# Expert weights in 16 KB runs for w1 and w3, split 2048 columns at a time, with the low part written in place

### Which function is being tuned?

```python
def expert_block(args):
    xblk, e = args
    return (jax.nn.silu(xblk @ w1[e]) * (xblk @ w3[e])) @ w2[e]
...
out = jnp.zeros((T + 1, D), yb.dtype).at[buf_tok].add(yb * buf_w[:, None])
```

### Which lines change?

- `w1` and `w3` are viewed with row `8p + k` in partition `p`, so that a partition's 16 KB are one run in memory; before, they were eight rows of 2 KB, 128 rows apart. `w2` keeps its rows of 4 KB. To match, the transposes of x take every eighth column of the gathered rows, at a stride of 32 bytes.
- A split handles 128x2048 elements. `w_hi` has four buffers of 2048 columns (two pieces; before one), and VectorE writes the low part over the raw values in the slot itself. `w_lo` is gone.
- The next load of a slot waits for `w_used` of its piece, TensorE's last use, and no longer for VectorE's split.
- ScalarE takes all 1024 columns of a block's result out of PSUM in one instruction; VectorE takes none.
- Around blocks 0 and 1 the order on ScalarE and VectorE differs: the first halves of w1 and w3 are split ahead of x of block 0, and w1 of block 1 ahead of its x.
- The first three gathers take their indices straight from the table; before, each index column was copied first.

```diff
--- before.py
+++ after.py
@@ -216,11 +216,14 @@
     h2 = region3(32, 2, T)
     h2T = region3(80, 2, T)
     x_ring = region3(176, 2, D)
-    w_hi, w_lo = halves("w_hi", 144, 4, D), halves("w_lo", 160, 4, D)
+    WIDE = 2 * D
+    w_hi = halves("w_hi", 144, 4, WIDE)
     x_hi, x_lo = halves("x_hi", 128, 2, D), halves("x_lo", 136, 2, D)
     y_pair = region(0, 2 * NT * D).rearrange("p (i j d) -> p i j d", i=NT, j=2)
     m_slots = [region3(kb, KD, HALF) for kb in (32, 48, 0, 16, 64, 80)]
     m_slots2 = [region3(kb, KF, D) for kb in (32, 48, 0, 16, 64, 80)]
+    m_raw = [region3(kb, 2, WIDE) for kb in (32, 48, 0, 16, 64, 80)]
+    m_lo = [halves(f"m_lo{n}", kb, 2, WIDE) for n, kb in enumerate((32, 48, 0, 16, 64, 80))]
...
@@ -333,8 +336,8 @@
     win_v = w_in.rearrange("(k p) c -> p k c", p=P)
     wout_v = w_out.rearrange("(k p) c -> p k c", p=P)
     xt_v = x_t.rearrange("(k p) t -> p k t", p=P)
-    w1_v = w1.rearrange("e (k p) c -> e p k c", p=P)
-    w3_v = w3.rearrange("e (k p) c -> e p k c", p=P)
+    w1_v = w1.rearrange("e (p k) c -> e p k c", p=P)
+    w3_v = w3.rearrange("e (p k) c -> e p k c", p=P)
     w2_v = w2.rearrange("e (k p) c -> e p k c", p=P)
...
-    def quarter(piece, r):
-
-        return piece.rearrange("p a b -> p (a b)")[:, r * D:(r + 1) * D]
+    def every(row, n, k):
+
+        return row.rearrange("p (c n) -> p n c", n=n)[:, k, :]
...
-            sp.wait_ge(lo_ready, 4)
+            sp.wait_ge(w_used, 2)
             sp.dma_start(m_slots[0], w3_v[2]).then_inc(ld_m[0], 16)
-            sp.wait_ge(lo_ready, 8)
+            sp.wait_ge(w_used, 4)
             sp.dma_start(m_slots2[1], w2_v[1]).then_inc(ld_m[1], 16)
             with sp.Fori(0, (NE - 4) // 2) as i:
                 for odd in range(2):
                     b = 2 * i + (3 + odd)
                     s1, s3, s2 = (2, 3, 4) if odd == 0 else (5, 0, 1)
-                    q = 24 * i + 12 * (1 + odd)
-                    sp.wait_ge(lo_ready, q)
+                    q = 12 * i + 6 * (1 + odd)
+                    sp.wait_ge(w_used, q)
                     sp.dma_start(m_slots[s1], w1_v[b]).then_inc(ld_m[s1], 16)
-                    sp.wait_ge(lo_ready, q + 4)
+                    sp.wait_ge(w_used, q + 2)
                     sp.dma_start(m_slots[s3], w3_v[b]).then_inc(ld_m[s3], 16)
-                    sp.wait_ge(lo_ready, q + 8)
+                    sp.wait_ge(w_used, q + 4)
                     sp.dma_start(m_slots2[s2], w2_v[b - 1]).then_inc(ld_m[s2], 16)
             b = NE - 1
-            q = 12 * (b - 2)
-            sp.wait_ge(lo_ready, q)
...
-            sp.wait_ge(lo_ready, 12 * NE)
+            sp.wait_ge(w_used, 6 * NE)
...
@@ -544,23 +547,22 @@
                 pool.indirect_dma_start(y_rows, bass.IndirectOffsetOnAxis(ap=idx, axis=0), y_sb, None,
                                         bounds_check=2 * T - 1, oob_is_err=False).then_inc(s, 16)
 
-            def gather_block(b, q, ring_used=True):
-                if ring_used:
-                    pool.wait_ge(xg_tr, b - 1)
+            def gather_block(b, q):
+                pool.wait_ge(xg_tr, b - 1)
                 pool.tensor_copy(xidx[:, q:q + 1], ttab[:, bass.ds(b, 1)]).then_inc(xidx_ready, 1)
-                stand(pool, xidx_ready, b + 1)
+                stand(pool, xidx_ready, b - 2)
                 gather(xidx[:, q:q + 1], x_ring[:, q, :], ld_g[q])
 
             def scatter_block(b, q):
                 pool.wait_ge(y_act, b + 1)
-                pool.wait_ge(y_dve, b + 1)
                 pool.tensor_copy(sidx[:, q:q + 1], tbl[:, bass.ds(b, 1)]).then_inc(sidx_ready, 1)
                 stand(pool, sidx_ready, b + 1)
                 scatter(sidx[:, q:q + 1], y_sent[q])
 
-            gather_block(0, 0, ring_used=False)
-            gather_block(1, 1, ring_used=False)
-            gather_block(2, 0)
+            for b in range(3):
+                if b == 2:
+                    pool.wait_ge(xg_tr, 1)
+                gather(ttab[:, b:b + 1], x_ring[:, b % 2, :], ld_g[b % 2])
             with pool.Fori(0, (NE - 4) // 2) as i:
                 for odd in range(2):
                     gather_block(2 * i + (3 + odd), 1 - odd)
...
-            def w_high(n, piece, free=True):
-
-                for r in range(4):
-                    if free:
-                        act.wait_ge(w_used, n + (r - 3))
-                    act.activation(w_hi[:, r, :], quarter(piece, r), ACT.Copy).then_inc(hi_ready, 1)
+            def w_high(n, buf, s, r, free=True):
+
+                if free:
+                    act.wait_ge(w_used, n - 3)
+                act.activation(w_hi[:, buf, :], m_raw[s][:, r, :], ACT.Copy).then_inc(hi_ready, 1)
...
@@ -793,50 +794,56 @@
 
             def y_out(y_done):
                 act.wait_ge(w_used, y_done)
-                act.activation(y_sb[:, 0:HALF], ps[:, 3, :], ACT.Copy).then_inc(y_act, 1)
+                act.activation(y_sb, ps[:, 3:5, :].rearrange("p a b -> p (a b)"), ACT.Copy).then_inc(y_act, 1)
 
             act.wait_ge(ld_m[0], 16)
-            w_high(0, m_slots[0], free=False)
+            w_high(0, 0, 0, 0, free=False)
+            w_high(1, 1, 0, 1, free=False)
+            act.wait_ge(ld_m[1], 16)
+            w_high(2, 2, 1, 0, free=False)
             x_out(0, 0)
-            act.wait_ge(ld_m[1], 16)
-            w_high(4, m_slots[1])
-            silu_out(4)
+            w_high(3, 3, 1, 1, free=False)
+            silu_out(2)
+            act.wait_ge(ld_m[2], 16)
+            w_high(4, 0, 2, 0)
+            w_high(5, 1, 2, 1)
             x_out(1, 1)
-            act.wait_ge(ld_m[2], 16)
-            w_high(8, m_slots[2])
 
             def block_step(b, n, q, n3, n2, n1, sent, last=False):
 
                 s3, s2, s1 = (3, 4, 5) if q == 1 else (0, 1, 2)
                 act.wait_ge(ld_m[s3], n3)
-                w_high(n, m_slots[s3])
+                w_high(n, BUF[q], s3, 0)
                 if b is not first:
-                    act.wait_ge(w_used, n - 4)
+                    if sent is not None:
+                        act.wait_ge(y_sent[1 - q], sent)
+                    y_out(n - 2)
+                w_high(n + 1, BUF[q] + 1, s3, 1)
+                act.wait_ge(ld_m[s2], n2)
+                w_high(n + 2, (BUF[q] + 2) % 4, s2, 0)
                 g_out(b - 1)
                 silu_out(n)
-                act.wait_ge(ld_m[s2], n2)
-                w_high(n + 4, m_slots2[s2])
+                w_high(n + 3, (BUF[q] + 3) % 4, s2, 1)
+                act.wait_ge(ld_m[s1], n1)
+                w_high(n + 4, BUF[q], s1, 0)
                 if not last:
-                    act.wait_ge(w_used, n - (8 if b is not first else 4))
                     x_out(b + 1, 1 - q)
-                act.wait_ge(ld_m[s1], n1)
-                w_high(n + 8, m_slots[s1] if not last else m_slots2[s1])
-                if b is not first:
-                    act.wait_ge(y_sent[q], sent)
-                y_out(n + 8)
+                w_high(n + 5, BUF[q] + 1, s1, 1)
 
             first = 1
-            block_step(first, 12, 1, 16, 16, 16, 0)
-            block_step(2, 24, 0, 32, 32, 32, 16)
+            BUF = (0, 2)
+            block_step(first, 6, 1, 16, 16, 16, None)
+            block_step(2, 12, 0, 32, 32, 32, None)
             with act.Fori(0, (NE - 4) // 2) as i:
-                block_step(2 * i + 3, 24 * i + 36, 1, 16 * i + 32, 16 * i + 32, 16 * i + 32, 16 * i + 16)
-                block_step(2 * i + 4, 24 * i + 48, 0, 16 * i + 48, 16 * i + 48, 16 * i + 48, 16 * i + 32)
+                block_step(2 * i + 3, 12 * i + 18, 1, 16 * i + 32, 16 * i + 32, 16 * i + 32, 16 * i + 16)
+                block_step(2 * i + 4, 12 * i + 24, 0, 16 * i + 48, 16 * i + 48, 16 * i + 48, 16 * i + 16)
             b = NE - 1
-            block_step(b, 12 * b, 1, 256, 256, 256, 16 * (b // 2), last=True)
-            act.wait_ge(w_used, 12 * b + 8)
+            block_step(b, 6 * b, 1, 256, 256, 256, 16 * (NE // 2 - 1), last=True)
+            act.wait_ge(y_sent[1], 8 * NE - 16)
+            y_out(6 * b + 4)
             g_out(b)
             act.wait_ge(y_sent[0], 8 * NE)
-            y_out(12 * b + 12)
+            y_out(6 * b + 6)
             n_over = act.value_load(over[0:1, 15:16], min_val=0, max_val=N_OVER)
             for q in range(2):
                 act.wait_ge(y_sent[q], 8 * NE)
...
@@ -1121,10 +1128,10 @@
 
             as32 = lambda a: a.bitcast(F32)
 
-            def w_low(n, piece, quarters=range(4)):
-                for r in quarters:
-                    dve.wait_ge(hi_ready, n + (r + 1))
-                    dve.tensor_tensor(w_lo[:, r, :], quarter(piece, r), as32(w_hi[:, r, :]), ALU.subtract).then_inc(lo_ready, 1)
+            def w_low(n, buf, s, r):
+
+                dve.wait_ge(hi_ready, n + 1)
+                dve.tensor_tensor(m_lo[s][:, r, :], m_raw[s][:, r, :], as32(w_hi[:, buf, :]), ALU.subtract).then_inc(lo_ready, 1)
 
 
             rt = [0]
@@ -1201,7 +1208,7 @@
                 if i < NT - 1:
```

(166 more changed lines are left out.)

### Where does the old version spend its time?

How to read it: one execution, slowest core, us unless ns; L and a number is a source line. 1 busy time by engine, 2 the same in 40 slices (tenths; PEclk the granted TensorE clock), 3 DMA queues, 4 the chain that set the end, 5 groups by cost and what they waited for, 6 DMA issues and landing times.

```text
span 1310.1 us, 15347 instructions
## 1 busy us (share of the span) xinstructions
PE 1154.5 (88%) x5302; PEld 909.1 (69%) x5302; DVE 969.6 (74%) x1127; ACT 712.5 (54%) x823; POOL 183.1 (14%) x188
## 2 busy tenths in 40 slices
PE   4899989999988888999258999999999999999940
PEld 1477666777457876888257888888888888888830
DVE  4857766233577865544648999999999999999938
ACT  3565453121212032433217888888888888888835
POOL 0000000000123410000010222211222211222100
PEclk9899999999998998999559999999999999999975
DMA  9603221432301002222937999999999999999927
GB/s 354 223 1 129 73 89 33 161 129 75 118 1 67 1 2 113 72 90 82 344 121 269 369 376 367 368 361 362 376 373 370 365 359 374 390 371 369 345 111 290
DMA packets 118359, 289.54 MB, mean 221 GB/s; under 512 B 9024, under 2 KB 9264, under 8 KB 118192
## 3 DMA queue, kind: packets, MB, share of 16 engines
q1 hardware_dynamic: 102416, 247.04, 51.9%
q0 software_dynamic: 14720, 37.77, 8.0%
q10 hardware_dynamic: 1184, 4.21, 0.8%
HBM read 280.57 MB, written 25.20 MB: 233 GB/s over the span
## 4 chain that ended last, share of the span: by engine, by line
PE 77%; DVE 14%; DMA 4%; ACT 3%; issue 2%; SPq 0%; POOL 0%; DVEq 0%; POOLq 0%; ACTq 0%
PE banks L1379 20%; PE banks L1380 20%; PE banks L1381 20%; PE banks L1492 3%; PE banks L1411 3%; PE banks L1605 2%; PE banks L1358 1%; DVE buf L915 1%; DMA buf<-in_consts 1%; PE banks L1621 1%; PE banks L1569 1%; DMA buf<-in_w_ada 1%; PE banks L1461 1%; DVE buf L1347 1%; PE banks L1468 1%
## 5 line engine op out<-in xcount | busy, mean ns | idle before, releaser
L1127 DVE TENSOR_TENSOR w_lo<-buf,w_hi 128x1024 fp32r<-128x1024 f32 x384 | 461.2, 1222 | 29.6 <-ACT w_hi L784 7.2
L784 ACT ACTIVATE w_hi<-buf 128x1024 fp32r<-128x1024 f32 x384 | 406.7, 1062 | 110.0 <-PE banks L1381 98.8
L1379 PE MATMUL banks<-w_hi,x_hi 128*128 128x512 f32 x512 | 204.8, 400 | 6.0 <-DVE w_lo L1127 3.6
L1381 PE MATMUL banks<-w_hi,x_lo 128*128 128x512 f32 x512 | 201.6, 394 | 0.0
L1380 PE MATMUL banks<-w_lo,x_hi 128*128 128x512 f32 x512 | 201.5, 394 | 0.0
L1379 PEld LDWEIGHTS banks<-w_hi,x_hi 128*128 128x128 f32 x512 | 97.2, 190 | 26.7 <-issue 3.8
L1381 PEld LDWEIGHTS banks<-w_hi,x_lo 128*128 128x128 f32 x512 | 97.1, 190 | 21.5
L1380 PEld LDWEIGHTS banks<-w_lo,x_hi 128*128 128x128 f32 x512 | 97.2, 190 | 19.6
L1379 PE MATMUL banks<-w_hi,g_hi 128*128 128x512 f32 x256 | 104.7, 409 | 3.2 <-DVE g_lo L1273 3.2
L1381 PE MATMUL banks<-w_hi,g_lo 128*128 128x512 f32 x256 | 102.0, 399 | 0.0
L1380 PE MATMUL banks<-w_lo,g_hi 128*128 128x512 f32 x256 | 102.0, 398 | 0.0
(11 more groups left out here) (296 smaller groups left out, 2020.8 us busy)
## 6 DMA issues: line engine op xcount, KB each, us to landing
buf<-in_w SPq DMA_DIRECT2D x96, 2048.0 KB, 20.6
buf<-in_w_ada POOLq DMA_DIRECT2D x16, 1024.0 KB, 5.8
buf<-in_w_in SPq DMA_DIRECT2D x6, 2048.0 KB, 10.0
buf<-in_w_ada SPq DMA_DIRECT2D x4, 2048.0 KB, 20.8
buf<-y_rows SPq DMA_DIRECT2D x8, 1024.0 KB, 12.4
buf<-in_x_t SPq DMA_DIRECT2D x2, 2048.0 KB, 13.3
buf<-in_w_out SPq DMA_DIRECT2D x2, 2048.0 KB, 8.8
buf<-in_x SPq DMA_DIRECT2D x8, 512.0 KB, 3.3
```

Source lines behind the costliest of these rows:

```text
L784: act.activation(w_hi[:, r, :], quarter(piece, r), ACT.Copy).then_inc(hi_ready, 1)
L1127: dve.tensor_tensor(w_lo[:, r, :], quarter(piece, r), as32(w_hi[:, r, :]), ALU.subtract).then_inc(lo_ready, 1)
L1379: mm(out_, xh, wh, start=first_, stop=False)
L1381: return mm(out_, xl, wh, start=False, stop=last_)
```

### What were the times without the change?

| | |
|---|---|
| median of 3 runs (lowest to highest) | 1311.73 us (1309.32 to 1313.95) |
| the profiled execution | 1312.41 us, its span 1310.1 us |
| busy: PE, DVE, ACT, POOL | 88%, 74%, 54%, 14% of the span |
| mean granted TensorE clock | 0.939 |
| chain that ended last | PE 77%, DVE 14%, DMA 4%, ACT 3%, issue 2% |
| w_lo subtraction, 128x1024, x384 | 461.2 us busy, 1222 ns each |
| w_hi copy, 128x1024, x384 | 406.7 us busy, 1062 ns each |
| load of a 2048 KB piece, issue to landing | median 20.6 us (x96) |
| all DMA traffic | 118359 packets, 289.54 MB |

### Faster or slower?

Run time went down by 0.87%.

The changed kernel takes 1302.32 us (median of 7 runs, 1299.72 to 1304.43), the kernel before 1313.84 us beside it (7 runs, 1309.32 to 1314.89). The ratio is 0.9913 with a 95% interval of 0.9897 to 0.9930: faster by 0.87%, some 11.4 us. The forecast was 1305.5 us, with 1297 to 1318 as its range.

The account below looks back on a forecast made before the run. TensorE was taken to bound the blocks, with the DMA almost as tight; gains at the start less the end's cost, 2.0 + 4.0 + 1.0 - 0.4 = 6.6 us, led to 1305.5 us expected, between 1297 and 1318.

Parts of the forecast that it names:

- TensorE sets the pace in the blocks: In the blocks: TensorE, busy 100 of 100 us, sets the length; matmuls unchanged, so some 560 us should keep their length.
- The copy of the first gather's indices: Ahead of the first gather: the index copy, 2.0 us from its start to the gather's, goes.
- The gather itself: First gather, 8.08 us: the load of w3 of block 2 beside it now waits for TensorE, taking 4 us off.
- The order around blocks 0 and 1: Between blocks 0 and 1: with the splits put ahead of x, about 1 us of TensorE's idle time goes.
- The three terms: Start of the blocks: index copy 2.0 us, first gather 4.0 us, order of splits and x 1.0 us, all gains.
- The step that failed: End of the blocks: the single copy of y adds some 0.4 us; VectorE's lost copy of y is off the path.
- The DMA: Weight loads: almost as tight as TensorE, living off their early lead; slots come free later; nothing lost if 16 KB runs move faster.
- that case: Weight loads: if 16 KB runs move at the same rate as 2 KB rows, 2 to 4 us of the gain go.
- The strongest counter-case: All blocks: long runs 2% slower, or strided transposes 0.4 us a block, adds some 11 us: 1317 us; no chance of its own.

### Why was the prediction right, and where it was short?

**Main cause.** The kernel is 11.4 us faster (0.87%) because TensorE starts the experts' blocks sooner and ends them with a shorter pause at full clock. In the profiled executions 6.6 of 10.7 us lie between the routing table and the transposes of the first g, which come early in block 1, 2.5 us behind the last full block, and 0.4 us in the 30 blocks between them (537.0 against 536.6 us). The largest single part is the gather of block 0's token rows, 8.08 us before and 5.11 us after. The load of w3 of block 2, 2 MB, set out 0.15 us behind it before and sets out 16.7 us behind it now. With that load alone held back, the old kernel's gather took 4.31 us, its first g came 3.6 us sooner, and it ran at 0.9960 of its time (0.9944 to 0.9975). The timed runs also give the long runs a share that these traces do not show, some 2 to 4 us; it is taken up under what stays open.

**That TensorE sets the pace in the blocks** was right. It is busy for 100 of 100 us before and after, while VectorE goes from 96 to 88.

**The copy of the first gather's indices, 2.0 us in the forecast,** gave 1.2 us: the gather starts 8.9 us behind the start of the table's matmuls where it started 10.1 behind them, since 0.8 us ahead of its issue remain. **The gather itself, 4.0 us in the forecast,** gave 3.0 us. It does not come down to the 4.31 us of the old kernel with the load held. What fits the difference, though no run isolates it, is that GpSimd takes 2.22 us to issue it beside VectorE's subtraction of 2048 columns, and took 1.08 us beside one of 1024, with the load held as without.

**The order around blocks 0 and 1, 1.0 us in the forecast,** gave 1.2 us in the pause ahead of block 1. Put back alone, the old order makes the new kernel's pause 3.0 us longer and its time 1.8 us longer by the ratios, whose intervals overlap. Block 0 itself also ran 1.2 us shorter, since TensorE's matmuls went on at half rate for about 3 us from its first one where it had been 5.7. That part was in no term, and why the clock rose sooner was not isolated. Block 0 took 12.5 to 12.8 us in three traces with the new splits and 13.6 to 14.0 in four with the old ones, but 13.4 us in the new kernel with its index copies put back. The idle time ahead of it does not order them: 7.33 us went with 12.8, and 7.47 with 14.0. The Trainium skill's page "TensorE: Matmul & The Clock Gate", in its Part 1, has the engine's clock at one of two levels by how busy it has lately been; the traces agree, with 0.50 ahead of the first block and 1.00 inside the blocks.

**That the start came out near its forecast is in part luck.** The three terms add up to 7.0 us and the traces show 6.6, but index copy and gather were 1.8 us too high together, and 1.2 us in block 0 that nobody forecast made up for most of it. The whole gain was forecast at 6.6 us and came out at 11.4: of the 4.8 us between, 2.9 lie at the end of the blocks, 1.6 in stretches with no term (ahead of the table, between the ends, in the reading of y), 0.7 in the timed runs beyond the traces, less 0.4 at the start. The stated 1305.5 us is also 0.4 us above what a sum of 6.6 us takes from the 1311.7 us it started from.

**The step that failed** is the end of the blocks. It was taken as 0.4 us slower, for ScalarE's single copy of y, with VectorE's copy of y called off the path; it came out 2.5 us faster, and VectorE's copy was on the path. The old kernel's chain there, its last restart of TensorE in the timeline, and the copy of y behind the last matmul:

```profile
1251.96 1.07 ACT w_hi L784
1253.09 1.11 issue
1254.19 0.69 DVE buf L1282
1254.88 0.61 DVE g_lo L1273
...
1255.53 0.51 PE L1379 MATMUL banks<-w_hi,g_hi 128*128 128x512 f32 x1 [3.17 <-DVE g_lo L1273]
...
1263.06 0.70 DVE buf L1282
```

ScalarE could copy the last quarter of weights only when TensorE had used all of the piece before it. VectorE then subtracted that quarter (1253.05 to 1254.28 us, the piece called issue) and copied half of y (L1282) before it came to the low part of g, for which TensorE waited 3.17 us. TensorE restarted at full clock, fell to half within 2 us, and its last 24 matmuls took 1263.06 - 1255.53 = 7.5 us. The same in the changed kernel:

```profile
1244.19 1.02 ACT buf L797
1245.22 0.50 ACT g_hi L793
1245.74 0.70 DVE g_lo L1280
...
1246.48 0.50 PE L1382 MATMUL banks<-w_hi,g_hi 128*128 128x512 f32 x1 [1.95 <-DVE g_lo L1280]
...
1252.46 1.03 ACT buf L797
```

The weights are split well ahead and VectorE is free, so TensorE waits 1.95 us, the clock stays up, and the same matmuls take 1252.46 - 1246.48 = 6.0 us. How much of the shorter pause is owed to the weights and how much to the copy of y was not separated. Behind the last matmul the wider copy of y costs 0.3 us, about what was forecast, against 1.2 us of pause and 1.5 us of clock. ScalarE's copy of the y before it (1.02 us, at 1244.19) now stands on this path itself, ahead of g_hi. With one more such copy put there and nothing else touched at the end, the pause grew by 0.9 us, the matmuls took 7.5 us and the end came 2.5 us later. Over all kernels run, the clock fell in the four traces with a pause of 3.17 us and in none of the three with 1.95 us.

**The DMA** was read rightly: the old kernel lived off the lead of its loads. With w1 and w3 in rows of 2 KB all DMA traffic moved at about 368 GB/s where TensorE's pace asks for 379, and the time to landing grew from 16.6 to 22.5 us; in runs of 16 KB it stays near 11 us. The new kernel frees its slots later, and with its rows put back to 2 KB the body grew by 4.7 us in the profiled execution and the time by some 2 us in the timed runs, where 2 to 4 us had been forecast for that case. In the same way the held load alone cost the old kernel's body 5.8 us, and with long runs beside it 0.4 us. So, by the traces, the long runs are what lets the later loads go unpunished. The queue's packets fall from 102416 to 45072 and their time from 51.9% of 1310.1 us to 49.9% of 1299.4 us, which is 32 us on each of 16 engines, or 9 ns for each packet saved; with the long runs alone in the old kernel it was 7 ns. The Trainium skill's page "DMA: Bandwidth & Descriptors", under "Why small descriptors are slow (HBM only)", has a fixed overhead for every packet; by that rule fewer packets cost less, and the trace agrees in the direction.

**The strongest counter-case**, that long runs move more slowly or that the strided transposes cost 0.4 us a block, did not come: the eight transposes take 0.88 us, against 0.87 before, and the period of a block stays at 17.9 us.

**What stays open.** Two sizes of the timed runs are larger than their traces explain. The long runs alone made the old kernel 4.2 us faster (0.9968), and its profiled execution, the longest of its eight, shows none of it. The mean clock is not the reason: among runs with a mean granted clock of 0.938 or 0.939 the old kernel took 1313.5 to 1317.6 us, and with the long runs 1311.2 to 1313.8. The old kernel was profiled in a run of 1312.4 us while its median was 1313.8 to 1314.8; that most of its runs lose some microseconds to late weights would explain both, but no trace of such a run was taken. If so, the long runs are worth more in a usual run than the 0.4 us between the two profiled bodies, and part of the 11.4 us is theirs.

### What carries over to other kernels?

Ask what else is on the DMA queues when the first small transfer of a stage goes out: a large load that could wait 16 us made that one 3 to 4 us longer, and all work stood behind it. Hold a load back only if the loads have rate to spare afterwards. At the last block, look at what the engine that serves TensorE does in the meantime: a pause of 2 us there cost only itself, one of 3 us cost 1.5 us more in clock. These two lengths hold for that place: ahead of block 1 a wait of 2.37 us was followed by half clock in one trace of the new kernel and by full clock in another.

### What did the runs show of the hardware?

Weight loads of TensorE from columns 32 bytes apart take longer, yet the transposes do not. In the changed kernel and then in the kernel before, 760 to 1200 us:

```profile
L1608 PEld LDWEIGHTS banks<-buf,buf 128*128 128x128 f32 x192 | 24.9, 188 | 2.0
```

```profile
L1605 PEld LDWEIGHTS banks<-buf,buf 128*128 128x128 f32 x200 | 23.3, 140 | 3.2
```

The 188 ns are hidden behind the matmuls.

Two kinds of GpSimd's instructions became much longer with the new splits on VectorE, again in the changed kernel and then in the kernel before:

```profile
L547 POOL DMA_INDIRECT y_rows<-buf x25 | 78.0, 3119 | 22.1 <-POOL buf L558 22.1
L552 POOL COPY buf<-buf 128x1 int32 x24 | 32.2, 1340 | 0.0
```

```profile
L544 POOL DMA_INDIRECT y_rows<-buf x24 | 26.5, 1106 | 21.2 <-POOL buf L557 21.2
L550 POOL COPY buf<-buf 128x1 int32 x24 | 9.6, 402 | 0.0
```

The scatter's issue goes from 1106 to 3119 ns and the index copy from 402 to 1340 ns, while the issue of the gathers goes from 1372 down to 1024 ns. With the long runs alone both stay at 1106 and 402 ns, and with the new splits on rows of 2 KB they are 2892 and 1291 ns, so it goes with the splits and not with the run length. Whether their width or their new order makes it was not separated. The Trainium skill's page "SBUF — State Buffer", under "SBUF: two separate sides", has VectorE, in an instruction with two inputs in SBUF as the subtraction has, and GpSimd contend for a pair of ports that one of them holds for a whole instruction; the durations agree with that. It costs nothing in the blocks, where GpSimd waits most of the time, but ahead of the first block, where everything waits for the first gather, its issue takes 2.22 us for 1.08.
